# Rotating the eight samples' query rows first, an earlier and denser schedule of key pages, and the samples' softmax before the last group of the input projection

## The chip, the cores and the metric

The kernel runs on one core of a Trainium2 chip, as one program written out engine by engine. TensorE (PE in the profile; PEld is its weight load), VectorE (DVE), ScalarE (ACT), GpSimd (POOL) and the DMA queue of SyncE (SP) each run their own list of instructions in order and wait for each other on semaphores. The metric is the device time of one execution in microseconds (us).

## The reference, cut to what matters

One layer of a decoder for a prompt of 256 rows and for 8 samples of one row each, whose past of 1,024 positions lies in a paged cache. All is float32.

```
q, k, v, gates = project(rmsnorm(x), w_in)          # 8192 columns, prompt and samples together
aq, ak = rope(aq), rope(ak)
# a sample's attention: its past keys and values are gathered by the page table
k_past = cache_k[l][page_table]                     # 8 samples x 8 pages of 128 positions x 8 heads x 128
gate = einsum('bhqd,bhnd->bhqn', qf, kmean)         # blocks of 256 keys; the best 3 and the own block are kept
p = softmax(where(mask, einsum('bhqd,bhqnkd->bhqnk', qf, kg), -inf))
att = einsum('bhqnk,bhqnkd->bhqd', p, vg)
merged = sigmoid(gr) * (ret @ w_ret_o) + sigmoid(ga) * (att @ w_att_o)
y = x + merged @ w_o;  y = y + hier_moe(rmsnorm(y)) # 32 experts; then a final norm
```

`ret` is the retention branch (4 heads) with a state per sample that is read, updated and written.

## The kernel before, in words

**Groups.** TensorE makes the input projection in 64 *groups* m = 0 to 63 of 128 columns (`features(m // 2, m % 2, m, hT)`, eight products of 128x264 each), and after it groups 64 to 71 (retention's output, `ret_out(f)`, f = 0 to 7), 72 to 79 (attention's output) and 80 to 87 (`w_o`). Into the loop over m, each engine has other work written out by m: transposing the finished rows back (`rows_of`, up to group 40), the prompt's attention (`attention(m - 24)`, groups 24 to 49), retention (groups 40 to 62), and the samples' retention (`sample_state(b)` on VectorE, `sample_out(b)` on TensorE, groups 49 to 60).

**Units.** Weights come as *units* of 1 MB into a ring of six slots, in the order of `UNITS`: 32 units of `w_in` (two groups each), then retention's output weights `ret_o` (4) mixed with 32 units `v` (two value pages each), then `att_o` and `w_o`. SyncE issues unit n once unit n - 6 has been used. The MoE's weights follow.

**Key pages.** The samples' scores are made by VectorE: `page(p)` for p = 0 to 63 (sample b = p // 8) multiplies a key page of 128x1024 (0.52 MB) with that sample's query row, spread over 128 partitions, in eight instructions of 128x128 (L1227), one a head. Four page buffers exist, so page p is fetched once page p - 4 is done. When VectorE makes them is set by `pages_by(m)`: after its other work of group m it makes pages until `pages_by(m)` are done. SyncE issues unit n and after it all key pages up to `pages_by(2 * (n - 5) + 1) + 4`; since it works in order, a page that waits for a buffer holds up the units behind it.

**Query rows.** GpSimd rotates q and k. For n = 0 to 7 (256 columns each, four of q, four of k) it waits for the copies of groups 2n and 2n + 1, rotates the prompt's two heads and then the samples' two heads, in six instructions a head, every second one followed by a wait (`link`). After n = 3 it writes the samples' query rows out to `q_rows`; SyncE's first key page waits for that. TensorE's prompt attention and VectorE's `own_score` (group 24) wait for all eight (`rope_done`).

**The first attention head on VectorE.** At group 24 `own_score` makes the scores of the samples' new keys, at group 25 `a_max(0)` the maxima of the prompt's first head; ScalarE waits for both in its own list (`f_nT` before the rows of group 24, `a_mx` at group 25), and the copies that TensorE needs for its groups 27 and up stand behind them in that list.

**The samples' state.** Sample b's value row comes twice 0.26 MB wide into `gain` (L538), issued by GpSimd when `sample_state(b - 1)` has used the buffer; its state (0.5 MB) comes into one of three buffers `xs` (L522), and ScalarE scales it (L725).

**The samples' softmax.** At group 61 TensorE transposes the scores of all 64 pages. After its loop VectorE runs `sample_norm`, then block choice and maximum; ScalarE takes the exponentials after group 63; TensorE makes `ret_out(0)` and `ret_out(1)`, transposes the weights of the softmax, and begins the values: `values(j)` for j = 0 to 31 multiplies two value pages, with `ret_out(2)` to `(5)` ahead of j = 8 and j = 16.

Of the kernel before, what the change touches and what calls it, by code (L numbers as in the profile page):

```python
# [22 lines left out]
P = 128  # L23
# [141 lines left out]
def build(nc, x_prompt, x_sample, cache_k, cache_v, state_ret, page_table, norm_mix, w_in, w_ret_o, w_att_o,  # L165
# [3 lines left out]
    with ctx:  # L169
# [300 lines left out]
        def _(pool):  # L470
# [7 lines left out]
            def rope(z, zd, c, q, cd=0):  # L478

                for x, tmp, rows, t0, nt in ((z, rtmp, P, 0, 2), (zd, rtmd, NB, 2, 1)):  # L480
# [4 lines left out]
                    for h in range(2):  # L485
                        x1, x2 = v[:, :, 128 * h:128 * h + 64], v[:, :, 128 * h + 64:128 * h + 128]
                        ta, tb = tmp[0:rows, 0:nt, h, 0:64], tmp[0:rows, 0:nt, h, 64:128]
                        pool.tensor_tensor(ta, x2, sin, ALU.mult)
                        link(pool.tensor_tensor(tb, x1, sin, ALU.mult))
                        pool.tensor_tensor(x1, x1, cos, ALU.mult)  # L490
                        link(pool.tensor_tensor(x2, x2, cos, ALU.mult))
                        pool.tensor_tensor(x1, x1, ta, ALU.subtract)
                        link(pool.tensor_tensor(x2, x2, tb, ALU.add))
# [114 lines left out]
        def _(act):  # L608
# [87 lines left out]
            for m in range(2 * N_IN):  # L696
# [19 lines left out]
                if m >= 40:  # L716
                    retention(m)
                if m == 42:
# [10 lines left out]
            act.wait_ge(f_mx, 1)  # L729
            act.activation(sc64, sc64, ACT.Exp, bias=sm64[:, 2:3], accum_out=sm64[:, 3:4]).then_inc(f_ex, 1)  # L730
            act.activation(sm64[:, 4:5], sm64[:, 1:2], ACT.Exp, bias=sm64[:, 2:3]).then_inc(f_ex, 1)
# [84 lines left out]
        def _(pe):  # L816
# [144 lines left out]
            for m in range(2 * N_IN):  # L961
# [15 lines left out]
                if m == 61:  # L977
# [6 lines left out]
                if m == 63:  # L984
                    pe.wait_ge(d_N, 1)
                    pe.wait_ge(r_N, 2 * RH)
                    for j in range(2):
                        mm = tr(nps[0][:, P * j:P * (j + 1)], ydec[:, P * j:P * (j + 1)], P)
                    mm.then_inc(d_X, 1)

            pe.wait_ge(d_Xc, 1)
            pe.wait_ge(r_Xc, RH)
# [18 lines left out]
            ret_out(0)  # L1011
            ret_out(1)
# [148 lines left out]
        def _(v):  # L1161
# [163 lines left out]
            for m in range(2 * N_IN):  # L1325
# [24 lines left out]
                if soft:  # L1350
                    a_scale(h)
            sample_norm()


            v.wait_ge(f_S, 1)
            v.wait_ge(r_X, RH)
# [21 lines left out]
            v.wait_ge(r_silu, 1)  # L1378
            v.wait_ge(d_X, 1)
            rsam = retT[:, :, S:T].rearrange("p (h j) b -> p j h b", j=2)  # L1380
            v.tensor_tensor(rsam, rsam, nps[0][:, 0:2 * P].rearrange("p (j h c) -> p j h c", j=2, h=RH)[:, :, :, 0:NB],
                            ALU.mult).then_inc(d_Xc, 1)
# [6 lines left out]
            v.sem_inc(f_P, 1)  # L1389

# [201 lines left out]
```

## Time and profile before

| | us |
|---|---|
| median of 3 runs (863.35 to 864.68) | 863.57 |
| the profiled execution's own time | 861.8 |
| its span | 859.8 |
| PE busy | 694.1 (81%) |
| DVE busy | 310.1 (36%) |
| POOL busy | 218.1 (25%) |
| ACT busy | 143.9 (17%) |
| HBM over the span | 302 GB/s |

The span is what the profiler saw of one execution; its own time is 2.0 us longer. A busy PE is not PE at its peak, and a share over the whole span hides that the stages have different limits, so the prediction reads stage by stage.

### The profile page before, as it was taken

What the parts mean: (1) busy time and instruction counts of PE and PEld (TensorE: products, weight loads), DVE (VectorE), ACT (ScalarE), POOL (GpSimd) and SP (SyncE); (2) the same over time, 40 slices, a digit from 0 to 9 for tenths busy, and PEclk for the clock granted to TensorE, in tenths of its full rate; (3) what the DMA queues carried; (4) which work ended last, traced back from release to release, by engine and by line L of the source; (5) the groups of instructions that cost most, each with busy time, mean ns of one, the idle gap of its engine ahead of it and who ended that gap; (6) DMA issues with size and microseconds to landing.
All of it is one profiled execution on the core that took longest, in us unless ns stands there. A gap on an engine that the chain in (4) does not pass through costs nothing.

```text
span 859.8 us, 11774 instructions
## 1 busy us (share of the span) xinstructions
PE 694.1 (81%) x3840; PEld 490.3 (57%) x3840; DVE 310.1 (36%) x1585; ACT 143.9 (17%) x406; POOL 218.1 (25%) x404
## 2 busy tenths in 40 slices
PE   3999995999999689889799936149998978797840
PEld 2888874888887567334178825135554545454510
DVE  2001978997678465000012162741111111111116
ACT  3112121323252221000000101011111111111102
POOL 0388974880003132000000000012332112222111
PEclk9999996999999899999999975559999999999975
DMA  9635899999879984999997451009999999999822
GB/s 315 203 129 192 299 329 343 311 311 365 278 250 343 351 306 142 362 400 409 396 299 299 160 220 48 0 15 380 389 395 398 406 391 399 392 402 395 314 107 79
DMA packets 97247, 247.75 MB, mean 288 GB/s; under 512 B 11005, under 2 KB 56701, under 8 KB 88867
## 3 DMA queue, kind: packets, MB, share of 16 engines
q1 hardware_dynamic: 83874, 220.28, 69.2%
q0 software_dynamic: 9776, 20.37, 7.1%
q10 hardware_dynamic: 3536, 6.34, 2.1%
q8 instruction: 32, 0.52, 0.2%
q14 instruction: 29, 0.23, 0.1%
HBM read 241.91 MB, written 17.50 MB: 302 GB/s over the span
## 4 chain that ended last, share of the span: by engine, by line
PE 35%; DMA 24%; DVE 19%; SPq 12%; POOL 4%; issue 3%; ACT 1%; DVEq 0%; POOLq 0%; ACTq 0%
PE zps L842 17%; DVE kall L1227 9%; SPq L413 7%; DMA kall<-in_w_up 6%; PE nps L1105 6%; DMA kall<-in_cache_k 4%; DMA ring_all<-in_w_ret_o 4%; DMA zdec<-in_w_up 3%; SPq L417 3%; DMA gain<-v_rows 3%; PE nps L1006 2%; PE zps L820 2%; PE zps L1095 1%; PE bps L1125 1%; DMA xs<-in_state_ret 1%
## 5 line engine op out<-in xcount | busy, mean ns | idle before, releaser
L842 PE MATMUL zps<-hT,ring_all 128*128 128x264 f32 x1152 | 276.3, 395 | 1.6 <-DVE hT L1408 1.0
L842 PEld LDWEIGHTS zps<-hT,ring_all 128*128 128x128 f32 x1152 | 219.2, 195 | 42.1 <-issue 3.7
L1227 DVE CUSTOM_DVE_ANT_0 kall<-kall,qb 128x128 f32<-128x128 f32 x512 | 139.0, 337 | 85.2 <-DMA kall<-in_cache_k 82.7
L1105 PE MATMUL nps<-ring_all,retT 128*64 128x256 f32 x512 | 65.2, 412 | 18.5 <-DMA ring_all<-in_w_up 17.4
L564 POOL DMA_INDIRECT y_rows<-zatt,sidx_i x32 | 32.4, 1012 | 180.7 <-DVE zatt L1533 180.7
L1006 PE MATMUL nps<-ring_all,zret 128*64 128x512 f32 x256 | 58.9, 599 | 9.3 <-DMA ring_all<-in_cache_v 8.2
L1527 DVE TENSOR_TENSOR retT<-retT,nps 128x128 f32<-128x128 f32 x32 | 9.2, 288 | 152.2 <-ACT retT L770 152.2
L1105 PEld LDWEIGHTS nps<-ring_all,retT 128*64 128x64 f32 x512 | 43.0, 148 | 36.2 <-issue 21.3
L626 ACT ACTIVATE retT<-zps 128x128 f32<-128x128 f32 (+2 forms) x72 | 31.0, 432 | 120.9 <-PE zps L1095 54.6
L554 POOL DMA_DIRECT2D h_rows<-zatt x3 | 1.6, 539 | 192.0 <-DVEq L1202 192.0
L559 POOL DMA_INDIRECT zatt<-h_rows,tidx_i x32 | 30.3, 945 | 65.6 <-DVEq L1511 48.4
L1006 PEld LDWEIGHTS nps<-ring_all,zret 128*64 128x64 f32 x256 | 16.8, 136 | 49.6 <-issue 26.3
L626 ACT ACTIVATE zt<-zps 128x264 f32<-128x264 f32 x48 | 18.6, 388 | 151.8 <-PE zps L842 151.8
L1227 DVE DVE_READ_ACCUMULATOR2_ANT scores<- 128x1 f32 x512 | 40.5, 79 | 0.0
L1095 PEld LDWEIGHTS zps<-cst,zatt 64*128 64x128 f32 x256 | 30.7, 199 | 17.2 <-issue 17.2
L1095 PE MATMUL zps<-cst,zatt 64*128 64x64 f32 x256 | 35.1, 278 | 5.1 <-DMA zatt<-h_rows,tidx_i 5.1
L1395 DVE TENSOR_TENSOR hT<-zps,zatt 128x264 f32<-128x264 f32 x8 | 3.5, 432 | 96.5 <-PE zps L842 96.3
L1105 PE MATMUL nps<-zdec,retT 128*64 128x256 f32 x256 | 29.4, 382 | 7.0 <-DMA zdec<-in_w_up 7.0
L1105 PE MATMUL nps<-kall,retT 128*64 128x256 f32 x256 | 29.4, 382 | 5.1 <-DMA kall<-in_w_up 5.0
L770 ACT ACTIVATE retT<-nps 128x128 f32<-128x128 f32 x32 | 8.9, 277 | 143.3 <-PE nps L1105 143.3
L842 PE MATMUL zps<-retT,ring_all 128*128 128x264 f32 x128 | 29.7, 389 | 3.8 <-DMA ring_all<-in_w_ret_o 3.4
L538 POOL DMA_DIRECT2D gain<-v_rows x16 | 8.8, 549 | 87.2 <-DVE xs L1310 82.7
(316 smaller groups left out, 810.6 us busy)
## 6 DMA issues: line engine op xcount, KB each, us to landing
ring_all<-in_w_in SPq DMA_DIRECT2D x32, 1024.0 KB, 8.9
kall<-in_cache_k SPq DMA_DIRECT2D x64, 512.0 KB, 5.9
ring_all<-in_cache_v SPq DMA_DIRECT2D x64, 512.0 KB, 7.6
ring_all<-in_w_gate SPq DMA_DIRECT2D x16, 1024.0 KB, 17.1
ring_all<-in_w_up SPq DMA_DIRECT2D x16, 1024.0 KB, 25.6
ring_all<-in_w_down SPq DMA_DIRECT2D x16, 1024.0 KB, 25.0
kall<-in_w_gate SPq DMA_DIRECT2D x8, 1024.0 KB, 17.3
kall<-in_w_up SPq DMA_DIRECT2D x8, 1024.0 KB, 25.1
```

What stands on the lines that cost most here:

```text
L413: sp.dma_start(gate_up_w[b][:, 2048 * a:2048 * (a + 1)], w[0, bass.ds(e, 1)].rearrange("o (p k) f -> p (o k f)", k=KT)).then_inc(gu_in[b], 16)
L417: sp.dma_start(down_w[b].rearrange("p (f n) -> p f n", f=FB), w_down[0, bass.ds(e, 1)].rearrange("o (f p) n -> p (o f) n", p=P)).then_inc( ...
L559: pool.indirect_dma_start(out=xg[par], out_offset=None, in_=h2_rows, in_offset=bass.IndirectOffsetOnAxis(ap=col, axis=0), bounds_check=T - ...
L564: pool.indirect_dma_start(out=y_rows.rearrange("r (c d) -> (r c) d", c=2), out_offset=bass.IndirectOffsetOnAxis(ap=col, axis=0), in_=ysb[p ...
L626: return act.activation(out, in_, ACT.Copy)
L820: return pe.transpose(out, in_, ident[0:rows, 0:rows])
L842: mm = pe.matmul(zps[m % 2][:, 0:T], w[:, k, P * fb:P * (fb + 1)], rhs[:, k, :], start=(k == 0), stop=(k == KT - 1))
L1006: mm = pe.matmul(nps[0][64 * c:64 * (c + 1), :], pw[:, 512 * p + 64 * b:512 * p + 64 * (b + 1)], ring[n % RING][:, DM * k + 512 * c:DM * k ...
L1095: mm = pe.transpose(zps[par][:, CAP * k:CAP * (k + 1)], xg[par][:, k:DM:KT], ident[0:CAP, 0:CAP])
L1105: mm = pe.matmul(nps[par][CAP * c:CAP * (c + 1), 0:2 * P].rearrange("p (a f) -> p a f", a=2), xgT[par][:, CAP * k:CAP * (k + 1)], w[:, :, ...
L1227: ins = v.tensor_tensor_reduce(kh, kh, qb[b % 2][:, P * h:P * (h + 1)], 1.0, 0.0, ALU.mult, ALU.add, scores[:, pg, AH * b + h:AH * b + h + 1])
L1527: v.tensor_tensor(hid[par], hid[par], nps[par][:, P:2 * P], ALU.mult).then_inc(e_ac, 1)
```

## The change

Four edits. (1) GpSimd first rotates only the samples' q rows for n = 0 to 3 (and the prompt's for n = 0 in between), writes `q_rows`, and then does the prompt's rest. (2) Both heads go in one instruction: six instructions where twelve were, each twice as long a row. (3) `pages_by` starts at group 10 instead of 12, with 2 pages a group up to group 23, then 5 in 4 groups, then one a group, and reaches 64 at group 55 instead of 58. (4) The transposes of the scores move from group 61 to 58, the exponentials from behind group 63 to group 61, `sample_norm` behind the block choice, and the values go ahead of `ret_out`: units in the order eight `v`, one `ret_o`, and `ret_out` in pairs behind j = 7, 15 and 23, the last two behind the values as before.

```
     for j in range(N_O):
+        order += [("v", k) for k in range(8 * j, 8 * j + 8)]
         order.append(("ret_o", j))
-        order += [("v", k) for k in range(N_V) if min(k // 8, 2) == j]
-    order = [u for u in order if u != ("ret_o", 3)] + [("ret_o", 3)]
...
 def pages_by(m):
-    if m < 12:
+    if m < 10:
         return 0
+    if m < 24:
+        return 2 * (m - 9)
     if m < 40:
-        return 3 * (m - 11) // 2
-    return min(NB * NPG, 42 + -(-22 * (m - 39) // 19))
+        return 28 + 5 * (m - 23) // 4
+    return min(NB * NPG, 48 + m - 39)
...
-            def rope(z, zd, c, q, cd=0):
-                for x, tmp, rows, t0, nt in ((z, rtmp, P, 0, 2), (zd, rtmd, NB, 2, 1)):
+            def rope(z, zd, c, q, cd=0, parts=(0, 1)):
+                for x, tmp, rows, t0, nt in [((z, rtmp, P, 0, 2), (zd, rtmd, NB, 2, 1))[i] for i in parts]:
...
-                    for h in range(2):
-                        x1, x2 = v[:, :, 128 * h:128 * h + 64], v[:, :, 128 * h + 64:128 * h + 128]
...
+                    v = v.rearrange("p t (h d) -> p t h d", h=2)
+                    x1, x2 = v[:, :, :, 0:64], v[:, :, :, 64:128]
...
-            for n in range(8):
+            for n in range(4):
                 pool.wait_ge(n_done, 4 * (n + 1))
-                rope(zatt, zdec, 256 * n, n < 4)
+                rope(zatt, zdec, 256 * n, True, 0, (1,))
+                if n == 1:
+                    rope(zatt, zdec, 0, True, 0, (0,))
+            pool.dma_start(q_rows, qrow).then_inc(q_out, 16)
+            for n in range(1, 8):
+                pool.wait_ge(n_done, 4 * (n + 1))
+                rope(zatt, zdec, 256 * n, n < 4, 0, (0,) if n < 4 else (0, 1))
                 pool.sem_inc(rope_done, 1)
-                if n == 3:
-                    pool.dma_start(q_rows, qrow).then_inc(q_out, 16)
+            pool.sem_inc(rope_done, 1)
...
+                if m == 61:
+                    act.wait_ge(f_mx, 1)
+                    act.activation(sc64, sc64, ACT.Exp, bias=sm64[:, 2:3], accum_out=sm64[:, 3:4]).then_inc(f_ex, 1)
...
-                if m == 61:
+                if m == 58:
                     pe.wait_ge(page_done, NB * NPG)
...
             for j in range(N_V):
-                if j in (8, 16):
+                values(j)
...
+                if j in (7, 15, 23):
...
+                    ret_out(j // 4 - 1)
                     ret_out(j // 4)
-                    ret_out(j // 4 + 1)
-                values(j)
```

GpSimd's list, before, in the first two steps n = 0 (zatt is the prompt's rows, zdec the samples', rtmp and rtmd scratch):

```order
L488 TENSOR_TENSOR rtmp<-zatt,cst 128x2x64 [waits pool_chain]
L489 TENSOR_TENSOR rtmp<-zatt,cst 128x2x64
L490 TENSOR_TENSOR zatt<-zatt,cst 128x2x64 [waits pool_chain]
L491 TENSOR_TENSOR zatt<-zatt,cst 128x2x64
L492 TENSOR_TENSOR zatt<-zatt,rtmp 128x2x64 [waits pool_chain]
L493 TENSOR_TENSOR zatt<-zatt,rtmp 128x2x64
L488 TENSOR_TENSOR rtmd<-zdec,cst 8x64 [waits pool_chain]
L489 TENSOR_TENSOR rtmd<-zdec,cst 8x64
L490 TENSOR_TENSOR zdec<-zdec,cst 8x64 [waits pool_chain]
L491 TENSOR_TENSOR zdec<-zdec,cst 8x64
```

and of the change, around the write of the query rows:

```order
L493 TENSOR_TENSOR zdec<-zdec,cst 8x2x64 [waits pool_chain]
L494 TENSOR_TENSOR zdec<-zdec,cst 8x2x64
L495 TENSOR_TENSOR zdec<-zdec,rtmd 8x2x64 [waits pool_chain]
L496 TENSOR_TENSOR zdec<-zdec,rtmd 8x2x64
L506 DMA q_rows<-zdec 8x1024 [waits pool_chain]
L491 TENSOR_TENSOR rtmp<-zatt,cst 128x4x64 [waits n_done]
L492 TENSOR_TENSOR rtmp<-zatt,cst 128x4x64
L493 TENSOR_TENSOR zatt<-zatt,cst 128x2x2x64 [waits pool_chain]
```

Behind the write stand the prompt's rotations that stood ahead of it: 30 rotating instructions lie ahead of it in the change, 96 before. SyncE's list from its first unit to its first key page (kall), before:

```order
L370 DMA ring_all<-in_w_in 128x8x256 x6
L370 DMA ring_all<-in_w_in 128x8x256 [waits z_ready] x6
L384 DMA qb<-q_rows 128x1024 [waits q_rows_out,page_table_in]
L388 TENSOR_LOAD ptab
L388 ISA x2
L389 ISA
L389 DMA kall<-in_cache_k 128x1024
```

One unit fewer stands ahead of the first key page in the change (x5 where x6 is), behind it eight pages ahead of the next unit instead of seven, and then four between two units instead of three. On VectorE the first instruction of `own_score` has 144 page instructions ahead of it before, which are 18 pages, and 224 in the change, which are 28. TensorE's list from the scores' transposes (scores) to the first `ret_out` (retT), before:

```order
L820 MATMUL bps<-cst,scores 64x128 [waits r_Xc,page_done]
L820 MATMUL bps<-cst,scores 64x128 x7
L983 MATMUL mps<-sn,cst 64x8 [waits f_nT]
L842 MATMUL zps<-hT,ring_all 128x264 [waits slot_in1,z_free0]
L842 MATMUL zps<-hT,ring_all 128x264 x7
L842 MATMUL zps<-hT,ring_all 128x264 [waits z_free1]
L842 MATMUL zps<-hT,ring_all 128x264 x7
L820 MATMUL nps<-cst,zatt 128x128 [waits r_N,d_N]
L820 MATMUL nps<-cst,zatt 128x128
L842 MATMUL zps<-retT,ring_all 128x264 [waits z_free0,slot_in2,r_Xc,d_Xc]
L842 MATMUL zps<-retT,ring_all 128x264 x7
```

and the same stretch of the change, from group 62 to the first values (the scores' transposes stand higher up, at group 58):

```order
L851 MATMUL zps<-hT,ring_all 128x264 [waits slot_in1,z_free0]
L851 MATMUL zps<-hT,ring_all 128x264 x7
L851 MATMUL zps<-hT,ring_all 128x264 [waits z_free1]
L851 MATMUL zps<-hT,ring_all 128x264 x7
L829 MATMUL bps<-cst,zret 128x64 [waits f_P]
L829 MATMUL bps<-cst,zret 128x64 x7
L1014 MATMUL bps<-zret,cst 128x64
L1006 MATMUL nps<-ring_all,zret 64x512 [waits slot_in2,f_PTc]
L1006 MATMUL nps<-ring_all,zret 64x512 x3
```

No `ret_out` lies between group 63 and the softmax's transposes any more, so whatever `f_P` still waits for there is idle time of TensorE.

## Rows read from the trace of the kernel before

**Rows 1.** The page: the chain that ended last, by line

```profile
PE zps L842 17%; DVE kall L1227 9%; SPq L413 7%; DMA kall<-in_w_up 6%; PE nps L1105 6%; DMA kall<-in_cache_k 4%; DMA ring_all<-in_w_ret_o 4%; DMA zdec<-in_w_up 3%; SPq L417 3%; DMA gain<-v_rows 3%; PE nps L1006 2%; PE zps L820 2%; PE zps L1095 1%; PE bps L1125 1%; DMA xs<-in_state_ret 1%
```

**Rows 2.** Timeline of PE, 56 to 147 us: start, us, instruction, idle before

```profile
56.79 0.49 PE L820 MATMUL nps<-cst,zt 128*128 128x128 f32 x3
...
130.00 3.73 PE L842 MATMUL zps<-hT,ring_all 128*128 128x264 f32 x16
139.96 0.90 PE L820 MATMUL nps<-cst,zt 128*128 128x128 f32 x3 [6.23 <-ACT zt L626]
...
146.33 1.09 PE L842 MATMUL zps<-hT,ring_all 128*128 128x264 f32 x2
```

**Rows 3.** Timeline of POOL, 34 to 42 us, while VectorE makes no page

```profile
34.66 0.45 POOL L488 TENSOR_TENSOR rtmp<-zatt,cst 128x128 f32<-128x128 f32 x1 [32.23 <-ACT zdec L626]
...
35.60 0.46 POOL L490 TENSOR_TENSOR zatt<-zatt,cst 128x128 f32<-128x128 f32 x1
...
40.33 0.31 POOL L488 TENSOR_TENSOR rtmd<-zdec,cst 8x64 f32<-8x64 f32 x1
...
41.00 0.31 POOL L490 TENSOR_TENSOR zdec<-zdec,cst 8x64 f32<-8x64 f32 x1
```

**Rows 4.** The chain in order of time, at 74 us

```profile
74.18 2.17 DMA q_rows<-zdec
```

**Rows 5.** Timeline of DVE, 82 to 87 us and at 187 us

```profile
82.42 0.29 DVE L1227 CUSTOM_DVE_ANT_0 kall<-kall,qb 128x128 f32<-128x128 f32 x1 [68.83 <-DMA kall<-in_cache_k]
...
85.23 0.53 DVE L1227 CUSTOM_DVE_ANT_0 kall<-kall,qb 128x128 f32<-128x128 f32 x1
...
86.37 0.53 DVE L1227 CUSTOM_DVE_ANT_0 kall<-kall,qb 128x128 f32<-128x128 f32 x1
...
187.74 1.03 DVE L1243 TENSOR_SCALAR sm<-sm,st 128x128 f32<-128x128 f32 x1
```

**Rows 6.** Timeline of POOL at 187 us

```profile
187.65 2.04 POOL L519 TENSOR_TENSOR kdd<-zret,cst 128x512 f32<-128x512 f32 x2 [0.18 <-POOL zdec L493]
```

**Rows 7.** The page instructions (L1227) alone, in three stretches

```profile
core 0: us, DVE busy (x), PEclk, DMA share, GB/s
82.42:119.94 37.52, 37.30 (x225) 1.00 0.88 307
119.94:134.04 14.10, 7.31 (x65) 1.00 1.02 372
190.02:195.19 5.17, 5.17 (x48) 1.00 0.99 339
```

**Rows 8.** Timeline of ACT at 135 us

```profile
135.82 0.38 ACT L626 ACTIVATE zret<-nps 128x256 f32<-128x256 f32 x1 [10.10 <-DVE sn L1251]
```

**Rows 9.** All engines and the DMA in two stretches

```profile
96.00:120.00 24.00, 23.52 (x116) 19.71 (x114) 23.78 (x143) 5.80 (x27) 21.92 (x49) 1.00 0.97 342
120.00:144.00 24.00, 13.56 (x65) 10.96 (x65) 15.10 (x117) 4.08 (x15) 7.50 (x16) 0.84 1.02 376
```

**Rows 10.** The chain in order of time: value rows of b = 3 and b = 5

```profile
276.83 9.64 DMA gain<-v_rows
...
301.60 4.82 DMA gain<-v_rows
```

**Rows 11.** Timeline of DVE: the state of b = 7; block choice's first and last instruction

```profile
320.80 1.67 DVE L1310 SCALAR_TENSOR_TENSOR xs<-gain,qkd,xs 128x256 f32<-128x256 f32 x4 [3.97 <-ACT xs L725]
...
328.04 0.16 DVE L1357 TENSOR_TENSOR zret<-mps,cst 64x8 f32<-64x8 f32 x1 [1.28 <-PE mps L983]
...
334.76 0.15 DVE L1376 TENSOR_SCALAR zret<-zret 64x1 f32<-64x1 f32 x1
```

**Rows 12.** Timeline of PE: first `ret_out`, first and last values

```profile
335.92 7.39 PE L842 MATMUL zps<-retT,ring_all 128*128 128x264 f32 x32 [0.38 <-DVE retT L1381]
...
345.30 10.52 PE L1006 MATMUL nps<-ring_all,zret 128*64 128x512 f32 x48 [1.13 <-ACT zret L626]
...
427.32 1.94 PE L1006 MATMUL nps<-ring_all,zret 128*64 128x512 f32 x8 [0.76 <-DMA ring_all<-in_cache_v]
```

More of the change, by code:

```diff
@@ L484, in rope @@
                     cos, sin = (tab[:, :, f + (2 if q else 0), :] for f in (0, 1))
-                    for h in range(2):
-                        x1, x2 = v[:, :, 128 * h:128 * h + 64], v[:, :, 128 * h + 64:128 * h + 128]
[L487 to L493, printed above, removed]
+                    wide = [rows, nt, 2, 64]
+                    cos, sin = (f.unsqueeze(2).to_broadcast(wide) for f in (cos, sin))
+                    v = v.rearrange("p t (h d) -> p t h d", h=2)
+                    x1, x2 = v[:, :, :, 0:64], v[:, :, :, 64:128]
+                    ta, tb = tmp[0:rows, 0:nt, :, 0:64], tmp[0:rows, 0:nt, :, 64:128]
+                    pool.tensor_tensor(ta, x2, sin, ALU.mult)
+                    link(pool.tensor_tensor(tb, x1, sin, ALU.mult))
+                    pool.tensor_tensor(x1, x1, cos, ALU.mult)
+                    link(pool.tensor_tensor(x2, x2, cos, ALU.mult))
+                    pool.tensor_tensor(x1, x1, ta, ALU.subtract)
+                    link(pool.tensor_tensor(x2, x2, tb, ALU.add))
             pool.dma_start(wr[:, :, G:G + NE], w_re[0].rearrange("(p k) g e -> p k (g e)", k=KT)).then_inc(s_wre, 16)
             pool.wait_ge(s_const, 16)
-            for n in range(8):
+            for n in range(4):
                 pool.wait_ge(n_done, 4 * (n + 1))
-                rope(zatt, zdec, 256 * n, n < 4)
+                rope(zatt, zdec, 256 * n, True, 0, (1,))
[5 more added lines that the diff above has]
+                rope(zatt, zdec, 256 * n, n < 4, 0, (0,) if n < 4 else (0, 1))
                 pool.sem_inc(rope_done, 1)
-                if n == 3:
-                    pool.dma_start(q_rows, qrow).then_inc(q_out, 16)
+            pool.sem_inc(rope_done, 1)
             for t in range(2):
@@ L983, in _ @@
                     pe.matmul(mps[0:64, 512:512 + AH], cc("spread", NB), sn8[:, :], start=True, stop=True).then_inc(f_S, 1)
[L984 to L992, printed above, removed]
             def ret_out(f):
@@ L1018, in _ @@
             for j in range(N_V):
-                if j in (8, 16):
+                values(j)
+                if j == 4:
+                    pe.wait_ge(d_N, 1)
+                    pe.wait_ge(r_N, 2 * RH)
+                    for c in range(2):
+                        mm = tr(nps[1][:, P * c:P * (c + 1)], ydec[:, P * c:P * (c + 1)], P)
+                    mm.then_inc(d_X, 1)
+                if j in (7, 15, 23):
+                    if j == 7:
+                        pe.wait_ge(d_Xc, 1)
+                        pe.wait_ge(r_Xc, RH)
+                    ret_out(j // 4 - 1)
                     ret_out(j // 4)
-                    ret_out(j // 4 + 1)
-                values(j)
             ret_out(6)
@@ L1377, in _ @@
             v.sem_inc(f_mx, 1)
[L1378 to L1382, printed above, removed]
+            sample_norm()
             v.wait_ge(f_ex, 2)
@@ L1389, in _ @@
             v.sem_inc(f_P, 1)
+            v.wait_ge(d_X, 1)
+            rsam = retT[:, :, S:T].rearrange("p (h j) b -> p j h b", j=2)
+            v.tensor_tensor(rsam, rsam, nps[1][:, 0:2 * P].rearrange("p (j h c) -> p j h c", j=2, h=RH)[:, :, :, 0:NB],
+                            ALU.mult).then_inc(d_Xc, 1)
             for k in range(8):
```

9 lines of the change are left out of this document (2 added, 7 removed).

## The prediction, as it was put on record before the changed kernel ran

> **What bounds the kernel now.** I began with the chain of the whole program [rows 1]: TensorE's projection leads it, and behind it come VectorE's key pages (9%), the loads of pages and the samples' value rows. So up to 340 us the bound changes hands, and I went through TensorE's timeline there, looking only for idle time. Groups follow each other every 3.9 us (with the attention in them about 4.6 us) and TensorE hardly pauses, but for three places.
>
> First place, group 27. It ends at 133.7, and its successor begins at 146.33 [rows 2]. TensorE waits for ScalarE's copy, and ScalarE has itself waited 10.10 us for `own_score` on VectorE [rows 8], behind which `a_max(0)` stands. `own_score` could not come earlier, because 18 key pages stand ahead of it; they ended at 134.04 [rows 7].
>
> Second place, the samples' states, groups 50 to 60. A value row needs 4.8 us when the DMA is quiet and 9.6 us when it is not [rows 10], and the next one is issued only when the last is used. Third place, group 63 to the values: TensorE has `ret_out` for 7.4 us, then the values begin at 345.30 and end at 429.26, at the pace of their DMA (the last ones wait 0.6 to 0.8 us each) [rows 12]. Ring slots come free from 343.3 only, when the first `ret_o` unit is used.
>
> Behind the values all is one chain (output projections, router, experts), so what the change gains or loses up to their end it keeps.
>
> **Query rows first.** Now the last samples' rotation ends at 73.5 and the rows have landed at 76.35 [rows 4]; the first page instruction runs at 82.42 [rows 5], 6.1 us later. In the change the fourth rotation waits only for the rows of group 7, whose transposes run at 56.8 [rows 2]; ScalarE's copies behind them end, as elsewhere, about 1.1 us later, at 57.9. A pair of instructions takes 0.94 us for 128 elements a row and 0.67 us for 64 [rows 3], so 0.27 us more for 64 more. The samples' three pairs become 128 wide: 2.8 us, end 60.7. With 0.6 us to the DMA and its 2.2 us the rows land at 63.6, and page 0 runs at 69.7: **12.7 us earlier**.
>
> **Both heads in one instruction.** The prompt's pairs become 256 wide: 0.94 + 0.54 = 1.48 us alone. Together with pages it is another matter. When both engines work, three page instructions pass in 1.14 us, from 85.23 to 86.37 [rows 5], where alone they take 0.65 (three pages, 24 instructions, in 5.17) [rows 7]; and 1.14 us is also GpSimd's contended pair. The row at 187.74 says why: a VectorE instruction of 0.3 us takes 1.03 [rows 5], the length of one of GpSimd's two 128x512 instructions beside it, 2.04 us together [rows 6]. VectorE seems to get in between GpSimd's instructions: once inside a pair, twice around its wait. If that count stays and the instruction is longer, a page instruction waits longer. The prompt's pair then takes 1.14 + 0.54 = 1.68 us with three page instructions in it, the samples' 1.14 us. One n = 4 to 7 is 3 x 1.68 + 3 x 1.14 = 8.5 us with 18 page instructions, 2.25 pages. GpSimd is then through n = 7 at about 110 us (now 120), but VectorE has made only 10.4 pages from 69.7 to 110, 3.9 us each, where now it makes 14 in 37.5 us, 2.7 us each [rows 7]. The other bound is that the pace stays 2.7 us: 15 pages by 110.
>
> The Trainium skill says of this in "SBUF — State Buffer", section "Who interferes with whom", that a VectorE instruction with two SBUF inputs, or one of a kind that can run in a two-port mode (tensor_scalar is), and a GpSimd instruction that reads SBUF exclude each other for the whole of an instruction, whoever came first. By that rule longer GpSimd instructions mean longer waits on VectorE, 3.9 us a page in the sum; if the two only shared a bandwidth, it would be 2.7 us. The stretched row agrees with the rule.
>
> **28 pages ahead of the first head, instead of 18.** This is the term that decides. After 110 us 17.6 pages are left. VectorE alone would need 1.77 us each [rows 7], so 31 us, end 141. The DMA must bring 13 pages (6.8 MB), three units between them (3.1 MB), two query rows spread wide (1.0 MB), and write k and v of the prompt (2.1 MB): 13.1 MB. It moved 342 and 376 GB/s in the two stretches where it was full [rows 9]; at 355 that is 37 us, page 27 landed at 147 and done at **149**, against 134.04. Behind it stand, as now, `own_score`, a page, `a_max`, a page, `a_scale` and TensorE's restart: now 12.3 us to 146.33, of which about 2 are a late page; I take 10.5. Group 28 begins at 159.6 instead of 146.33: **+13.3 us**. TensorE idles some 24 us in one piece there. Bounds: with 2.7 us a page early and the DMA full throughout, page 27 is done at 139, +3; with the DMA at 307 GB/s, as over the first stretch of [rows 7], and a page late here and there, 155, +19.
>
> From group 28 to 49 TensorE was the bound (about 2 us idle in 105) and stays it: VectorE then has 30 to 58 to make instead of 20 to 54, fewer a group, and idles more. That gives nothing back; at the bounds 1 us.
>
> **States.** The pages after group 49 are six instead of ten, and SyncE's list no longer stands at a page before its units. 2 to 3 MB, 6 to 9 us of DMA, leave the stretch in which a value row took 9.6 us. If it takes 4.8 as at 301, TensorE's two waits for it (some 6 and 2 us) shrink, and with them the slow clock after the first. I take **-5 us**; bounds 0 (the units' loads alone fill the queue) and -10.
>
> **Softmax and values.** In today's times: `sample_state(7)` ends at 322.5 [rows 11]; the scores lie ready since group 58, so block choice, 6.9 us [rows 11], runs from 323.2 to 330.1, the exponentials to 331.7, the division to 333.5, all beside groups 61 to 63 (the 1.2 us of transposes only move). TensorE ends group 63 at 335.3, transposes until 336.4, the copies take 1.1 us as before 345.30 [rows 12], and values begin at 337.6. The first slot is free at 339.5 instead of 343.3, the same 29 units must land up to the last v, so by DMA -3.8. By TensorE: 32 values of 1.96 us and three `ret_out` pairs of 7.4 us are 85 us, end 422.6 plus the odd wait, against 429.3. I take **-4.5**; bounds -3 and -6.5. ScalarE's reload of a table behind the exponentials has group 63 as cover; without it 1.3 us would be TensorE's.
>
> **Sum.** 13.3 - 5 - 4.5 = **+3.8 us**. The profiled execution took 861.8 us in all (span 859.8), so 865.6; the median of the runs is 863.57, 1.8 above it, so **867.4**, slower by 0.4%.
>
> **Rivals.**
> A. The stall at group 27 grows little. For it: by VectorE alone page 27 would be done at 141, and the DMA's rate is an average. Then +4, -5, -4.5: 858. It decides from the point where page 27 is done before 145; under that the change wins.
> B. The two sides cancel: page 27 done at 145, 863.5.
> C. The DMA cannot feed four pages and a unit each round: with four buffers a page behind a 1 MB unit lands late each time. Stall +19, states -2, values -4: 876.5. For it speaks that VectorE idled 6.8 us of 14.1 for pages right when the prompt's k and v were written [rows 7]; against it, that this stretch was its worst.
> D. The states' chain dissolves wholly (-12), stall +9: 856.
>
> **How the numbers follow.** Forecast (865.5 to 871.5) 0.40, A 0.28, B 0.14, C 0.13, D 0.05. A measurement here tells 0.2%, 1.7 us, from no change. Faster is A and D, 0.33; same is B, 0.14; slower is the forecast and C, 0.53. The range 857 to 877 takes in the bounds of the stall with the usual gains behind it and leaves out the worst of C and most of D; if the forecast's mechanism holds, 863 to 872.
>
> **What would show it.** The first page instruction near 70 us (step 1). Page instructions during the wide rotations 0.5 us or more apart (step 2); if they run 0.4 apart, A gains. The row that ends TensorE's gap after group 27: near 155 to 160, waiting for ScalarE, and ScalarE for `own_score`, over 20 us. The values' first row 8 us nearer to the end of group 63, their last 4 to 5 us nearer. If TensorE's gap is under 18 us, the forecast is wrong in its main term; if values wait for `f_P` long behind group 63, in its last.

## The result and the profile after

The changed kernel takes 871.77 us (median of 16 runs, 865.41 to 877.18), the one before 861.5 us in the same comparison (16 runs, 858.39 to 865.11). The ratio is 1.0116, interval 1.0091 to 1.0141: **10 us slower**. The profiled execution took 871.63 us with a span of 869.7, against 861.8 and 859.8, so the two traces differ by the same 10 us and can be compared stage by stage. Ratios and their intervals, here and below, come from runs at the kernels' usual speed (one of e1's ten took 1452.91 us and is not in its ratio), and so differ by up to 0.003 from the quotient of the medians.

| from, to | before | after | after less before |
|---|---|---|---|
| start to group 28's first product | 146.33 | 166.02 | +19.7 |
| group 28 to group 49 | 104.65 | 102.3 | -2.3 |
| group 49 to group 63's end (states) | 84.3 | 79.7 | -4.7 |
| group 63's end to the last value | 94.0 | 90.9 | -3.1 |
| first product of attention's output | 440.57 | 450.23 | +9.7 in all |

**The start.** GpSimd's part went as forecast. GpSimd's timeline (start, duration, engine, line, operation; the idle time before it in brackets):

```profile
61.35 0.60 POOL L506 DMA_DIRECT2D q_rows<-zdec  x1 [0.30 <-POOL zdec L496]
61.96 0.75 POOL L491 TENSOR_TENSOR rtmp<-zatt,cst 128x256 f32<-128x256 f32 x1
...
63.47 0.72 POOL L493 TENSOR_TENSOR zatt<-zatt,cst 128x256 f32<-128x256 f32 x1
...
77.68 0.87 POOL L493 TENSOR_TENSOR zatt<-zatt,cst 128x256 f32<-128x256 f32 x1
...
79.36 0.87 POOL L495 TENSOR_TENSOR zatt<-zatt,rtmp 128x256 f32<-128x256 f32 x1
```

The query rows go out at 61.35 instead of 74.18 [rows 4]. A wide pair starts every 1.51 us while GpSimd is alone (61.96 to 63.47) and every 1.68 us beside pages (77.68 to 79.36). VectorE's timeline beside such pairs:

```profile
88.02 0.80 DVE L1234 CUSTOM_DVE_ANT_0 kall<-kall,qb 128x128 f32<-128x128 f32 x1
...
88.76 0.80 DVE L1234 CUSTOM_DVE_ANT_0 kall<-kall,qb 128x128 f32<-128x128 f32 x1
...
89.49 0.28 DVE L1234 CUSTOM_DVE_ANT_0 kall<-kall,qb 128x128 f32<-128x128 f32 x1
...
89.70 0.53 DVE L1234 CUSTOM_DVE_ANT_0 kall<-kall,qb 128x128 f32<-128x128 f32 x1
```

From 88.02 to 89.70 three page instructions pass in 1.68 us, where 1.14 us did before [rows 5]: two of them take the length of a GpSimd instruction. The windows of L1234 alone (from:to length, VectorE busy and count, granted clock, DMA's share, GB/s) give the pace:

```profile
71.62:109.89 38.27, 38.27 (x161) 1.00 0.62 212
109.89:156.43 46.54, 31.12 (x289) 0.80 0.98 354
```

In the first 38.27 us ten pages are made, 3.83 us each, where 14 took 37.5 us before [rows 7]. In the second, 18 pages take 46.54 us and VectorE works at them for 31.12 of it: the DMA is full, 0.98. The chain of waits between 60 and 160 us has these transfers among its long pieces:

```profile
66.14 5.36 DMA kall<-in_cache_k
...
117.51 10.62 DMA kall<-in_cache_k
130.68 6.96 DMA kall<-in_cache_k
140.20 9.33 DMA kall<-in_cache_k
```

Page 0, issued 1.4 us behind a query row and with three pages right behind it, lands after 5.36 us. Pages 4 to 7, issued one by one with nothing else new on the queue, land after 3.2 to 3.3 us (page 4: 76.82 to 80.14). A page that is issued while units are on their way lands after 7 to 10.6. What stands ahead of it shows in SyncE's own queue, and what it costs in VectorE's timeline:

```profile
136.98 0.56 SPq L371 DMA_DIRECT2D ring_all<-in_w_in  x1
137.59 0.65 SPq L385 DMA_DIRECT2D qb<-q_rows  x1
140.20 5.43 SPq L390 DMA_DIRECT2D kall<-in_cache_k  x4
```
```profile
149.56 0.29 DVE L1234 CUSTOM_DVE_ANT_0 kall<-kall,qb 128x128 f32<-128x128 f32 x1 [5.00 <-DMA kall<-in_cache_k]
```

Page 24 could be issued at 140.20 only, when page 20 was done, behind a unit and a query row; it landed at 149.5, and VectorE had stood for 5.00 us. All such waits from 90 to 160 us, VectorE's waits in that stretch:

```profile
DVE kall L1234 <- DMA kall<-in_cache_k: 15.4, 6, 5.3
```

15.4 us in six waits (9.1 us before, in the same stretch). Page 27 is done at 156.43. Then `own_score`, `a_max` and the rest follow, and TensorE stands all that time, as its own timeline and ScalarE's show:

```profile
162.36 0.90 PE L829 MATMUL nps<-cst,zt 128*128 128x128 f32 x3 [30.04 <-ACT zt L634]
...
166.02 1.53 PE L851 MATMUL zps<-hT,ring_all 128*128 128x264 f32 x3
```
```profile
158.22 0.38 ACT L634 ACTIVATE zret<-nps 128x256 f32<-128x256 f32 x1 [33.94 <-DVE sn L1258]
```

The answers to [rows 2] and [rows 8]: 30.04 us idle in one piece where 6.23 us ended the stall before, and ScalarE's wait for `own_score` 33.94 instead of 10.10. The window of the whole core from 112 to 152 us takes in the last groups before the pause, which begins at 132.3, and its first half: TensorE is busy for 20 of 40 us, VectorE for 24.6, and the DMA's share is 1.02, 375 GB/s.

```profile
112.00:152.00 40.00, 20.32 (x101) 16.91 (x99) 24.58 (x229) 3.24 (x12) 1.71 (x4) 0.82 1.02 375
```

**States.** In the chain between 290 and 350 us a value row takes 8.68 us when the DMA is busy (9.64 before) and 4.75 when not (4.82 before) [rows 10]:

```profile
292.19 8.68 DMA gain<-v_rows
...
316.88 4.75 DMA gain<-v_rows
```

TensorE's waits there are 4.18, 2.13 and 1.55 us instead of 6.01, 2.12 and 1.54; 1.8 us of the 4.7 are in these waits. The transposes only move from group 61 to 58, within the stage. Another 1.2 us is group 53, where TensorE waited twice for VectorE before (0.85 us together) and does not now. The last 1.7 us is the clock of group 57: behind a wait as long as before (2.12 and 2.13 us) its 16 products took 5.51 us before and 3.83 now, at a granted clock of 0.75 and 1.00.

**Softmax and values.** Behind the last state VectorE has the block choice (336.41 to 343.4), `sample_norm` (to 347.2) and the division (L1385 to L1389), and ScalarE the exponentials between two reloads of its table, beside group 63; VectorE's, ScalarE's and TensorE's timelines:

```profile
336.41 0.15 DVE L1362 TENSOR_TENSOR zret<-mps,cst 64x8 f32<-64x8 f32 x1
...
343.29 0.15 DVE L1381 TENSOR_SCALAR zret<-zret 64x1 f32<-64x1 f32 x1
343.64 0.43 DVE L1326 BATCH_NORM_STATS2 gst<-mps 128x6 f32<-128x256 f32 x1 [0.21 <-DVE zret L1381]
...
346.63 0.54 DVE L1330 TENSOR_SCALAR zatt<-mps,gst 128x256 f32<-128x256 f32 x1
347.09 0.14 DVE L1385 TENSOR_TENSOR zret<-zret 64x1 f32<-64x1 f32 x1
...
347.93 0.75 DVE L1389 TENSOR_SCALAR zret<-zret 64x1024 f32<-64x1024 f32 x1
```
```profile
341.35 1.28 ACT L728 ACT_TABLE_LOAD   x1
343.52 1.15 ACT L728 ACTIVATE zret<-zret 64x1024 f32<-64x1024 f32 x1 [0.89 <-DVEq L1382]
...
344.97 1.28 ACT L719 ACT_TABLE_LOAD   x1
346.26 0.39 ACT L719 ACTIVATE zatt<-zps 128x264 f32<-128x264 f32 x1
```
```profile
348.78 0.71 PE L829 MATMUL bps<-cst,zret 64*128 64x64 f32 x8 [0.76 <-DVEq L1390]
...
350.84 1.51 PE L1006 MATMUL nps<-ring_all,zret 128*64 128x512 f32 x6 [1.13 <-ACT zret L634]
...
436.97 1.94 PE L1006 MATMUL nps<-ring_all,zret 128*64 128x512 f32 x8 [0.64 <-DMA ring_all<-in_cache_v]
```

Group 63 ends at 348.0; 0.76 and 1.13 us of waiting and the transposes are all that lie between it and the values at 350.84. These end at 438.91, at the DMA's pace as in [rows 12].

### The profile page after: what moved, and what is told of

It is laid out like the page before. It is cut to its first block, busy times and chain, and to the rows that moved or that the text cites. A ratio compares the mean times of both kernels' runs of the same rounds, so it can differ in the third digit from the quotient of the medians.

```text
span 869.7 us, 11634 instructions
## 1 busy us (share of the span) xinstructions
PE 691.5 (80%) x3840; PEld 490.3 (56%) x3840; DVE 319.4 (37%) x1585; ACT 146.1 (17%) x408; POOL 189.1 (22%) x260
## 4 chain that ended last, share of the span: by engine, by line
PE 43%; DMA 23%; DVE 19%; SPq 10%; issue 3%; ACT 1%; POOL 1%; DVEq 0%; POOLq 0%; ACTq 0%
PE zps L851 22%; DVE kall L1234 8%; SPq L414 7%; DMA zdec<-in_w_up 6%; PE nps L1112 6%; DMA ring_all<-in_w_ret_o 5%; DMA kall<-in_cache_k 4%; SPq L418 3%; DMA kall<-in_w_up 3%; PE nps L1006 3%; DMA gain<-v_rows 2%; PE zps L829 2%; PE zps L1102 1%; PE bps L1132 1%; PE mps L1132 1%
## 5 line engine op out<-in xcount | busy, mean ns | idle before, releaser
L1234 DVE CUSTOM_DVE_ANT_0 kall<-kall,qb 128x128 f32<-128x128 f32 x512 | 148.7, 357 | 81.0 <-DMA kall<-in_cache_k 78.6
L829 PE MATMUL nps<-cst,zt 128*128 128x128 f32 x144 | 24.0, 276 | 30.2 <-ACT zt L634 30.2
L1234 DVE DVE_READ_ACCUMULATOR2_ANT scores<- 128x1 f32 x512 | 41.0, 80 | 0.0
L829 PEld LDWEIGHTS nps<-cst,zt 128*128 128x128 f32 x144 | 16.2, 125 | 36.1 <-ACT zt L634 30.9
```

The source lines that it names most:

```text
L829: return pe.transpose(out, in_, ident[0:rows, 0:rows])
L1234: ins = v.tensor_tensor_reduce(kh, kh, qb[b % 2][:, P * h:P * (h + 1)], 1.0, 0.0, ALU.mult, ALU.add, scores[:, pg, AH * b + h:AH * b + h + 1])
```

## The experiments

Unless said otherwise each kernel is the changed one with one edit; e3 and e6 start from the kernel before. Times are medians, with the kernel before timed on the same chip. "Pause" is TensorE's idle time behind group 27, "values" the start of `values(0)`, both of the profiled execution.

| kernel | us | before | ratio (interval) | pause | values |
|---|---|---|---|---|---|
| changed kernel | 871.77 | 861.5 | 1.0116 (1.0091 to 1.0141) | 30.04 | 350.84 |
| e1_old_pages | 870.69 | 863.72 | 1.0086 (1.0052 to 1.012) | 12.74 | 348.69 |
| e2_one_head | 871.79 | 863.72 | 1.0085 (1.0055 to 1.0115) | 16.74, and 9.22 at 24 | 352.35 |
| e3_softmax_only | 862.5 | 863.72 | 0.9981 (0.9944 to 1.0017) | 8.05 | 345.48 |
| e4_18_pages | 857.53 | 863.72 | 0.9914 (0.9887 to 0.9941) | 8.14 | 339.55 |
| e5_23_pages | 860.76 | 862.61 | 0.9968 (0.9938 to 0.9998) | 18.32 | 341.29 |
| e7_15_pages | 852.34 | 862.61 | 0.9863 (0.9821 to 0.9905) | none; 4.30 for the softmax | 337.74 |
| e8_18_one_head | 851.37 | 862.61 | 0.9871 (0.9828 to 0.9914) | 8.45 at 24 | 331.63 |
| e9_late_writes | 874.19 | 862.61 | 1.0153 (1.0099 to 1.0207) | 28.18 | 350.75 |
| e6_rotate_only | 868.98 | 861.36 | 1.0104 (1.0048 to 1.016) | 12.29 | 348.18 |
| e10_six_buffers | 866.25 | 861.36 | 1.0056 (1.0027 to 1.0085) | 23.53 | 347.46 |
| e11_mixed | 847.34 | 861.36 | 0.9863 (0.9802 to 0.9924) | 1.69 at 24 | 325.51 |
| e12_mixed_six | 845.28 | 862.47 | 0.9794 (0.976 to 0.9829) | 1.89 at 24 | 326.76 |

**e1_old_pages: the table of before.**

```
-    if m < 10:
+    if m < 12:
         return 0
-    if m < 24:
-        return 2 * (m - 9)
     if m < 40:
-        return 28 + 5 * (m - 23) // 4
-    return min(NB * NPG, 48 + m - 39)
+        return 3 * (m - 11) // 2
+    return min(NB * NPG, 42 + -(-22 * (m - 39) // 19))
```

> The change with the page table of before (18 pages by group 23, 64 at group 58); query rows first, both heads in one instruction and the softmax and values order stay. Theory (the change loses because 28 pages, not 18, stand ahead of own_score): page 17 is done before 131 us, TensorE's gap behind group 27 is under 7 us instead of 30, group 28 begins before 144 us, and with 3 us gained behind group 63 the time is 5 to 10 us under the kernel before, some 14 to 20 under the change. Rival 1 (the wide instructions on GpSimd cost it): the gap stays over 15 us and the time stays over that of before. Rival 2 (the new order of softmax and values costs it): the gap goes, but values end no nearer to group 63 than before, and the time is at most 3 us under before.

The pause fell from 30.04 to 12.74, so the pages are the cause of most of it, but it did not fall under 7 and the kernel stayed slower. TensorE's timeline, at group 28 and at group 58:

```profile
145.13 0.90 PE L827 MATMUL nps<-cst,zt 128*128 128x128 f32 x3 [12.74 <-ACT zt L632]
```
```profile
324.31 1.27 PE L827 MATMUL bps<-cst,scores 128*64 128x128 f32 x8 [3.43 <-DVE scores L1232]
```

Two things were not reckoned with. With this table SyncE issues the first key page at 71.37, behind unit 11 (issued at 69.09), so page 0 runs at 80.07 and the early rows are lost; then the pages run beside wide rotations, 3.8 us each, and page 17 is done at 139.21, later than before (134.04). And the table reaches 64 only at group 58, where the transposes now wait for page 63, 3.43 us.

**e2_one_head: one head in an instruction again.**

```
-                    v = v.rearrange("p t (h d) -> p t h d", h=2)
-                    x1, x2 = v[:, :, :, 0:64], v[:, :, :, 64:128]
+                    for h in range(2):
+                        x1, x2 = v[:, :, 128 * h:128 * h + 64], v[:, :, 128 * h + 64:128 * h + 128]
...
```

> The change with one head an instruction again (twelve instructions of 128 elements a row instead of six of 256), the rest as changed. Theory: pages beside GpSimd take 2.7 us instead of 3.8, but the DMA bounds pages 14 to 27 anyway, so page 27 is done at 150 to 155 us instead of 156.4 and the time is 0 to 5 us under the change, still above before. Rival 1: page 27 done before 145 us and the time at or under that of before.

Page 9 is done at 102.8 instead of 109.89 (3 us a page again), page 17 at 125.58 instead of 132.43; but with 28 pages asked for, page 27 is done at 154.71, 1.7 us earlier only: of the 7 us that VectorE gains by page 9 nearly all is gone by page 27; VectorE waits 8.00 us for a page in one piece on the way. The time is that of the change, as expected (the intervals overlap). GpSimd, through later, makes TensorE wait at group 24:

```profile
129.06 1.12 PE L827 MATMUL mps<-cst,zatt 128*128 128x128 f32 x4 [9.22 <-POOLq L509]
...
160.62 0.90 PE L827 MATMUL nps<-cst,zt 128*128 128x128 f32 x3 [16.74 <-ACT zt L632]
```

**e3_softmax_only: the kernel before with the softmax moved and the values ahead of `ret_out`.**

```
-                if m == 61:
+                if m == 58:
                     pe.wait_ge(page_done, NB * NPG)
...
```

> The kernel before with the fourth edit alone (scores transposed at group 58, exponentials at group 61, values ahead of ret_out). Theory: group 27 is as before (gap 6 us), values begin 4 to 7 us sooner behind group 63 and end 3 to 5 us sooner, time 3 to 5 us under before. Rival 2: no faster than before, because TensorE's total work behind the softmax grows to the DMA's 84 us.

The gain did not come: nothing is gained or lost that can be told. The rival had the time right and the reason wrong. The move needs the pages early, and the old table has page 63 at group 58:

```profile
319.88 1.92 PE L820 MATMUL bps<-cst,scores 128*64 128x128 f32 x8 [4.61 <-DVE scores L1225]
```

The values begin 2.0 us behind group 63 instead of 10.0. But 4.61 us is spent waiting for page 63, and the 16 products of group 59 behind that wait take 5.68 us instead of 3.73. From group 58's start the values begin 34.5 us later (36.5 before), and with one `ret_out` pair more among them they end 121.4 us later (120.4 before).

**e4_18_pages, e5_23_pages, e7_15_pages: how many pages ahead of group 24.** All three end the table at group 55.

```
-        return 2 * (m - 9)
-    if m < 40:
-        return 28 + 5 * (m - 23) // 4
-    return min(NB * NPG, 48 + m - 39)
+        return 18 * (m - 9) // 14
+    return min(NB * NPG, 18 + 46 * (m - 23) // 32)
```

(e5 has 23 and 41 in it, e7 has 15 and 49.)

> The change with a table that starts at group 10, has 18 pages by group 23 and then goes evenly to 64 at group 55 (23 pages in 16 groups). Theory: gap behind group 27 under 6 us, group 28 before 143 us, no wait for pages at group 58, time 6 to 12 us under before and 0 to 3 under the change with the old table. Rival 3 (what counts is that all 64 pages are out of the way early, before the samples' states): the old table is slower than this one by more than 4 us.

> As the table with 18 pages by group 23 and 64 at group 55, but 23 by group 23. The table with 18 left TensorE a gap of 8 us behind group 27, the change's 28 pages one of 30. Theory (the gap is what pages ahead of own_score cost, some 2.2 us each): gap 18 to 20 us, time half way between the two, 860 to 867. Rival: the loss comes only from the last few pages of the 28 (a threshold), then the gap is under 13 us.

> The same table with 15 pages by group 23 and 64 at group 55. Theory: gap behind group 27 under 3 us; VectorE then has 1.53 pages a group to make, which it can, so the time is 2 to 5 us under that of the table with 18. Rival: the pages left over come back as waits at groups 28 to 48 or at group 58, and the time is that of the table with 18 or over it.

The same row of TensorE's timeline, in e4 and in e5:

```profile
140.91 0.90 PE L827 MATMUL nps<-cst,zt 128*128 128x128 f32 x3 [8.14 <-ACT zt L632]
```
```profile
150.49 0.90 PE L827 MATMUL nps<-cst,zt 128*128 128x128 f32 x3 [18.32 <-ACT zt L632]
```

18, 23 and 28 pages give pauses of 8.14, 18.32 and 30.04 us: 2.0 us for each page from 18 to 23, 2.3 from 23 to 28, and times of 0.9914, 0.9968 and 1.0116 of before. With 15 the pause behind group 27 is gone, the time is 5 us under e4's, as expected, and what is left of it is a wait for the first head's softmax (4.30), with three small ones later:

```profile
137.92 0.55 PE L827 MATMUL mps<-cst,sm 128*128 128x128 f32 x3 [4.30 <-DVEq L1250]
```

e4 beats e1, which has as many pages ahead of group 24, by 9.8 us of span (856.2 against 866.0), where 0 to 3 were expected. Up to group 28 it is 4.2 us ahead. From group 28 to 49 it gains another 4.1, since e1 waits 7.0 us there in small pieces (groups 30, 33, 36, 39 and 41) and e4 1.7. In the states it gains 2.2, and it loses 1.4 behind group 63. Of the 3.43 us at group 58 only a part shows in the 2.2, since e4 has a longer wait of its own in that stage (4.57 us at group 53). To have the pages out of the way by group 55, and evenly, was worth more than expected, as rival 3 said.

**e8_18_one_head: e4 with one head in an instruction.**

> The table with 18 pages by group 23, but one head an instruction on GpSimd. Says what the second edit is worth where pages ahead of the first head do not decide. Theory from the trace of the change: page instructions beside GpSimd run 2.7 instead of 3.8 us a page, but GpSimd is through its rotations 10 us later, so TensorE waits at group 24 for rope_done instead (some 9 us, as in the run with one head and the change's table): time 0 to 4 us over the table with 18 and wide instructions. Rival: wide instructions cost pages more than they give, and this is faster by 3 us or more.

```profile
129.70 1.11 PE L825 MATMUL mps<-cst,zatt 128*128 128x128 f32 x4 [8.45 <-POOLq L507]
```

Page 17 is done at 127.01 instead of 134.99; the pause behind 27 is gone, TensorE waits 8.45 us for `rope_done` instead, and the values begin 7.9 us earlier than in e4. So the rival came: 851.37 us against 857.53 (each with its own runs of the kernel before, 862.61 and 863.72). Narrow instructions put page 9 7 us earlier (103.07 against 110.0), and at page 17 these 7 us are still there; VectorE also waits for pages for 3.3 us up to then instead of 11.0. With 18 pages the wide instructions cost; with 28 (e2) the gain was gone by page 27.

**e9_late_writes: the prompt's k and v written some 60 us later**, behind the last of GpSimd's rotations and its product for retention, with ScalarE waiting for them before group 48.

```
+            for t in range(2):
+                pool.dma_start(k_prompt[0, 0].rearrange("s h d -> s (h d)")[P * t:P * (t + 1), :],
+                               zatt[:, t, 1024:2048]).then_inc(out_done, 16)
...
+                    act.wait_ge(out_done, 96)
```

> The change with the prompt's k and v (2.1 MB) written out some 60 us later, behind GpSimd's last rotations; nothing is left out. In the change VectorE waited 15.5 us for pages between 116 and 150 us, more than the 8 that the prediction had put there. Theory (the writes take the pages' share of the DMA): page 27 is done 4 to 7 us earlier (150 to 152), the gap is 25 us, the time 3 to 6 us under the change. Rival (pages are late because each fourth one stands behind a 1 MB unit with only four buffers): page 27 gains under 2 us.

Page 27 is done at 155.23, 1.2 us earlier, and the waits for pages are 13.5 us instead of 15.4; the pause is 28.18. The DMA moves 318 GB/s from 109.89 to 156.43 us, at a share of 0.93, where it moved 354 at 0.98. These 2.1 MB are not what keeps the pages late. The expected 3 to 6 us didn't come either: at 874.19 (1.0099 to 1.0207) the kernel is not faster than the change.

**e10_six_buffers: six buffers for the first 30 pages**, two of them in the states' tiles, which lie unused then; SyncE may issue six pages ahead.

```
+K6 = 30
+def k_slot(p):
+    return p % 6 if p < K6 else (p - K6) % 4
...
+         kpage += [xs[:, 1, :], xs[:, 2, :]]
...
-                while due and pages < min(NB * NPG, due + KRING):
+                while due and pages < min(NB * NPG, due + (6 if due + 6 <= K6 else 4)):
...
+            pool.wait_ge(page_done, K6)
```

> The change with six page buffers for the first 30 pages (two of them in xs, which is free until the samples' states come) and then four again; nothing is left out. In the change VectorE waited 15.4 us for pages between 90 and 160 us, and taking the 2.1 MB of writes away from there gave back only 1.2 us of the 24. Theory (pages are late because, with four buffers, one that stands behind a 1 MB unit and a spread query row lands 9 us after its issue and only three pages are left to work on): waits under 7 us, page 27 done at 147 to 150 us instead of 156.4, gap 21 to 24 us, time 5 to 8 us under the change. Rival (the DMA's bytes bound it): waits stay over 12 us and page 27 gains under 3 us.

VectorE's waits from 90 to 160 us, and TensorE at group 28:

```profile
DVE kall L1251 <- DMA kall<-in_cache_k: 6.4, 6, 2.2
DVE xs L1251 <- DMA xs<-in_cache_k: 2.5, 1, 2.5
```
```profile
156.68 0.90 PE L846 MATMUL nps<-cst,zt 128*128 128x128 f32 x3 [23.53 <-ACT zt L651]
```

8.9 us of waiting instead of 15.4, and the pause 6.5 us shorter (group 28 begins 5.7 us earlier, at 160.34), with nothing less to move. Page 27 is done at 150.76, 1.8 us from the forecast's 149. Two things differ in the transfers: pages 12 and 13 had landed by 106.41, where the change got them at 111.77 and 114.66, and from 109.88 to page 27's landing at 148.96 the DMA moved 374 GB/s, where the change had 359 up to its page 27 at 153.35.

**e6_rotate_only: the kernel before with the first two edits.**

> The kernel before with the first two edits alone (samples' query rows first, both heads in one instruction), old table, old softmax. Theory: the early rows are of little use, since with the old table the first key page stands behind unit 11, and pages beside wide rotations take 3.8 us instead of 2.7: page 17 is done at 138 to 140 us instead of 134, gap 12 us instead of 6, time 3 to 7 us over before. Rival: faster than before, since the rotations end 10 us sooner.

```profile
145.53 0.90 PE L827 MATMUL nps<-cst,zt 128*128 128x128 f32 x3 [12.29 <-ACT zt L633]
```

As in e1, page 0 runs at 81.05, because under the old table the first page stands behind a unit, and page 17 is done at 139.61. All came as expected, the time at 7.6 us over before a little beyond the 3 to 7. The earlier query rows bring nothing there and the wide instructions cost: 1.0104.

**e11_mixed: e4's table, the samples' heads in one instruction, the prompt's one by one.**

```
...
-                    wide = [rows, nt, 2, 64]
+                    for h in ((0, 1) if nt == 2 else (None,)):
+                        if h is None:
+                            wide = [rows, nt, 2, 64]
...
```

> The table with 18 pages by group 23 and 64 at group 55; the samples' two heads in one instruction, the prompt's one head an instruction. Theory (pages and rotations share a lock, three page instructions to a pair): 3.0 us a page beside the rotations (3.8 with wide ones, 2.8 with one head), GpSimd through at about 123 us, so TensorE waits 2 to 4 us at group 24 instead of 8.4 and has no gap behind group 27 over 3 us: time 2 to 5 us under the one with one head, 847 to 850 where before is 862. Rival: the wait at group 24 only moves to group 27, time as with one head.

```profile
121.53 0.66 PE L833 MATMUL mps<-cst,zatt 128*128 128x128 f32 x4 [1.69 <-POOLq L515]
```

Page 17 is done at 124.26, the wait at group 24 shrinks from 8.45 to 1.69, there is no pause behind 27, and the values begin at 325.51, 20 us earlier than before the change. The time is 4 us under e8's, as expected.

**e12_mixed_six: e11 with the six buffers of e10.**

> The fastest kernel so far (18 pages by group 23, samples' heads in one instruction, the prompt's one a piece) with six page buffers for the first 30 pages. Theory: with 18 pages VectorE waited only 3.4 us for pages between 90 and 160 us, and TensorE stood only 1.7 us at group 24 and some 2.5 at groups 30 and 31, so there is little for the buffers to give: 0 to 3 us under the same kernel with four, 845 to 848 where before is 861 to 863. Rival: the pages save as much here as with the change's table (5 us).

845.28 us against 862.47 (ratio 0.9794): of all kernels here the fastest, and 17 us under the kernel before. No wait for a page is left between 90 and 160 us. But that the six buffers add something to e11 is not shown: the intervals overlap, and the values begin at 326.76, not earlier than in e11. More than six buffers, or e7's table with e11's rotations, weren't tried.

## Why the prediction was right, and where a term was off

The forecast was 867.4, slower by 0.4%; measured is 871.77, slower by 1.2%. The mechanism is the one forecast: the pages ahead of the first head grow into a stall larger than what states and values give back. That the states came out near their forecast is luck in part, as told below.

- **Query rows first**: rows on their way at 61.35, landed at 64.65 (forecast 63.6), page 0 at 71.62 (69.7). The transfer took 3.30 us, not 2.2, and the page instruction came 7.0 us behind it, not 6.1. 2 us off.
- **Both heads in one instruction**: 1.51 us a pair alone (1.48), 1.68 beside pages (1.68), three page instructions in it, 3.83 us a page (3.9), ten pages at 110 (10.4), GpSimd through at 110 (110). The Trainium skill, in "SBUF — State Buffer", section "Who interferes with whom", has a VectorE instruction with two SBUF inputs and a reading GpSimd instruction exclude each other whole; the page instructions of 0.80 us beside GpSimd's of 0.87 agree. e2 and e8 show what that costs: nothing that can be told with 28 pages ahead of the first head, about 8 us at the values with 18.
- **28 pages ahead of the first head: the mis-sized term.** The forecast had page 27 done at 149, +13.3; it was done at 156.43, +19.7, beyond the bound of +19. The step that was mis-sized is "13.1 MB at 355 GB/s is 37 us, page 27 landed at 147": page 27 landed at 153.35. VectorE, which got page 24 at 149.53 and made four pages at 1.77 us each, was done 3.1 us behind that landing, not 2. The rate was right (359 GB/s over the 43.46 us up to the landing). The amount was not: at that rate it is 15.6 MB. With ten pages done at 110 and four buffers, the forecast took 14 as fetched; 12 had landed (page 11 at 106.48, page 12 at 111.77), so 16 were to come and not 13. That is 1.6 MB of the 2.5; the last 0.9 MB would be a part of a fourth unit, issued at 145.68 right behind page 27 (an estimate, by the sum). Seen from VectorE the same delay is 15.4 us of waits in the stretch: a page is issued only when the fourth before it is done, and behind a unit it lands 9 to 10 us later. The amount is not the whole of it, since e9 took 2.1 MB out of the stretch and page 27 landed 1.1 us earlier only. e10, with two buffers more and what they let SyncE issue ahead, took 6.5 us off the waits and 5.7 us off page 27. So four buffers are shown to be behind most of what the forecast missed. How much of that is the two pages fetched before 110, and how much the fuller queue afterwards, is not shown. Rival C's mechanism (a page behind a unit lands late with four buffers) was part of the truth, at the size it was given for the stall (+19), though not in its other terms (states -2, values -4). From page 27's end to group 28 it took 9.6 us, where the forecast had 10.5.
- **Group 28 to 49** gave 2.3 us back where nothing was expected: TensorE idled 1.3 us there before and 0.1 after, group 28's own products took 4.76 us instead of 5.58 because less of them ran at the lower clock, and the last 0.3 us are small differences in groups 30, 36 and 41.
- **States**: -5 forecast, -4.7 measured, but not as told. The value row was to take 4.8 us and takes 8.68 (9.64 before), so the first wait shrank by 1.8 us, not to nothing, the second not at all, and the slow products behind the first wait stayed (6.27 us before, 6.38 after). The rest came from places that the forecast didn't name: 1.2 us at group 53 and 1.7 us of clock at group 57. No experiment took this stage by itself, so why these three shrank stays open.
- **Softmax and values**: -4.5 forecast, -3.1 measured, the lower bound. The block choice took 7.0 us (6.9) beside groups 61 to 63. But the sum put the division right behind the exponentials, 1.8 us long, and left out `sample_norm`, which the change had moved between them: 343.64 to 347.2, while the exponentials were there at 344.95. So TensorE waits 0.76 us for the division, and the values begin 2.8 us behind group 63 (2.3 forecast); from there to the last value it is 88.1 us where the sum had 87.2, at the DMA's pace. e3 shows a condition that the prediction did not name: where the last page ends only at group 58, this edit by itself gains nothing that can be told.
- **Sum**: 19.7 - 2.3 - 4.7 - 3.1 = 9.6 us, and the spans differ by 9.9.

## What to carry to other kernels

Where work with its own transfers stands in front of something that others wait for, count what must be done before that point; here each page more ahead of the first head cost 2.0 to 2.3 us of TensorE's time, and the same kernel with 18 of them instead of 28 went from a ratio of 1.0116 to 0.9914. Reckon such a stretch transfer by transfer (issued when its buffer is free, landed so long after, behind what the queue holds), and not only as bytes over a rate: here the rate was right, and the count of what was already there at its start was not. Fewer, longer GpSimd instructions save GpSimd time and lengthen VectorE's instructions beside them; in e11 they are best where VectorE is idle (the samples' rows at the start), with short ones where others wait for VectorE.

## What the runs showed of the hardware

- Both engines are slowed where they run together: GpSimd's instruction of 128x256 takes 0.87 us beside pages and 0.72 alone, VectorE's page instruction 0.80 us beside it and 0.28 alone.
- The time from issue to landing of one 0.5 MB page was 3.2 to 3.3 us with nothing else new on the queue (pages 4 to 7), 5.36 us behind a query row and with three pages following, and 9.33 and 10.62 us behind a 1 MB unit and a query row.
- After either stall TensorE restarted at a granted clock of 0.50, the lower of its two levels, 1.2 GHz. Before the change it was back at 1.00 at 150.0, 10 us behind the restart at 139.96, and after it at 168.0, 5.7 us behind the restart at 162.36. Of group 28's products 3.7 us ran at the lower level before and 2.0 us after. So the longer pause cost no more in clock than the shorter; its price is the idle time.
- A reload of ScalarE's table took 1.28 us, and the next activation began 0.01 us behind its end (344.97 + 1.28, then 346.26). The Trainium skill, in "ScalarE: Activation LUTs", section "What ACT_TABLE_LOAD costs", puts a drain of 1.38 us on top, 2.66 us in all; at this place the trace shows no such time, neither there nor ahead of the load (0.02 us), and the measurement decides.
